# Seven norm sums folded on VectorE, the last tile of the down projection cut in two, and the order at two stage entries changed, in an eight-core decoder block

## The chip, the cores and the metric

The kernel runs on all eight cores of one Trainium2 chip. No core talks to another: each computes 2048 tokens of its own. The metric is the device time of the slowest core in microseconds (us).

## The reference

The reference is one decoder block over x of shape (2, 8192, 1024), in float32. Everything the kernel does is one of these lines:

```python
mod = c @ w_ada + b_ada                       # six vectors: sh1, sc1, gt1, sh2, sc2, gt2
h = rmsnorm(x, g_pre_mix) * (1 + sc1) + sh1
u_pool, u_x, u_b, u_c, z_a, z_b = split(h @ w_in)         # six slices of 1024
y_a = (window_mean(u_pool; 2, 4, 8, 16) - u_pool) @ w_pool * pool_scale
y_b = (u_b * dwconv3(u_c * u_x)) @ w_bout
merged = sigmoid(z_a) * y_a + sigmoid(z_b) * y_b
x = x + gt1 * rmsnorm(merged @ w_o, g_post_mix)
h = rmsnorm(x, g_pre_ffn) * (1 + sc2) + sh2
gate, val = split(dwconv3(h @ w_up))                      # 2 * 2816
x = x + gt2 * rmsnorm((gelu(gate) * val) @ w_down, g_post_ffn)
```

An rmsnorm needs, for each token, the mean of the squares of its 1024 features.

## The kernel before

**Layout.** Features lie on the 128 partitions, in eight chunks of 128; tokens run along the free axis. A core's 2048 tokens are two blocks (g = 0, 1) of 1024 tokens with a halo of 17 in front. A block is cut into three tiles of about 342 tokens (`TB`, L23). TensorE multiplies in bf16 into the eight PSUM banks. The banks go round in the order of `take` (L325): group number i waits until group i - 8 has been read out. So a late read-out stops TensorE eight groups on, even where the data of the next product is there.

**Stages of a block.** The first norm (called 1); the products P (pooling input) and ZA (first gate); UX, UC, UB (the convolution branch); ZB, BO and WO (second gate, its branch, output); norm 2 (after the mixer) and norm 3 (before the feed-forward part); `up` with the three taps, gelu and the product of the two halves (`GBUF`); `down`; norm 4 (after it). Four norms of three tiles in two blocks make 24 norm sums; the kernel calls `ones(which, g, n)` for norm `which`, block g, tile n.

**A norm sum.** ScalarE and VectorE write the squares of a tile's eight chunks in bf16 (`squares1` L590, `squares2`, `square3`, `squares4` L677, `square4` L1015). TensorE then runs eight matmuls against a 128x128 matrix that holds 1/1024 everywhere (`ones`, L359), which adds over chunks and partitions at once and leaves the mean in every partition. ScalarE turns it into the reciprocal root by Ln and Exp (`rs`, L566), and VectorE multiplies with it (`prenorm_x` L889, `postnorm` L979).

**The order.** Nothing plans at run time: each engine executes the order written in its part of `emit`, and waits on semaphores. Weights come through a ring of 13 buffers filled on the GpSimd queue; x and y move on the SyncE queue (`load`, `stream`, `store`, L1226 to L1264).

**Entry of the mixer, block 0** (VectorE L1065 to L1083, ScalarE L706 to L726). The last products P 6 and P 7 run while VectorE ends its window sums. It then runs `window_sums(g, 5)` whole, after that writes chunks 4 to 7 of the modulated h of three tiles (L1076), and masks the halo (`mask`). ScalarE writes chunks 0 to 3 (L714) and, tile by tile, reads out P 6 and P 7 (`u_evac`, L600), whose two buffers are those that `window_sums` 4 and 5 read. TensorE's next product is ZA 0 of tile 0.

**The switch of blocks** (TensorE L540 to L561, ScalarE L832 to L858, VectorE L1178 to L1201). While `down` of block 0 runs, the first norm of block 1 is made ready. Tile by tile x of block 1 is streamed into a buffer of one tile (`stream`, L1244 to L1249): the first when the last piece of `GBUF` is written, the next when `prenorm_x` of the tile before has read the buffer. `down` runs chunks 0 to 2 and then 3 for all tiles, and chunks 4 to 7 tile by tile (`TAILC` = 4). `ones(1, 1, 0)` stands behind down (3, 0), `ones(1, 1, 1)` behind the last product of tile 0, and `squares1(1, 1)` on ScalarE ahead of `squares4(0, 0)`.

**The end.** After the last `down` product TensorE sums tile 2, ScalarE makes the root, VectorE runs `postnorm4` in nine steps (L1022), and SyncE stores each chunk of tile 2 by itself, 171 KB each (L1256 to L1261).

## Time and profile before

| what | value |
|---|---|
| time, three runs | 1030.43, 1030.83 (median), 1121.62 us |
| the profiled execution: its time, its span | 1031.4 us, 1029.9 us |
| spans of the eight cores | 1021.1 to 1029.9 us, granted clock 0.979 to 0.993 |
| TensorE (PE) busy | 972.8 us, 94%, 6912 matmuls |
| VectorE (DVE) busy | 673.1 us, 65% |
| ScalarE (ACT) busy | 527.5 us, 51% |
| GpSimd (POOL) busy | 89.7 us, 9% |
| chain that ended last | PE 88%, DMA 4%, DVE 3% |

All times of the profile are from the start of the span of core 7, the slowest. A matmul's own duration (about 309 ns) is its latency; what it costs in a row of many is the distance of their starts. The granted clock is a share of full speed: 1.00 is 2.4 GHz and 0.50 is 1.2 GHz.

### The profile page before, as it was taken

The page shows a single profiled execution, that of the slowest core. Times are in us where ns is not written, and L with a number is a line of the kernel's source. Part 1 is how long each engine was busy: PE and PEld are TensorE (multiplying, and loading weights), DVE is VectorE, ACT ScalarE, POOL GpSimd, SP SyncE. Part 2 cuts the span into 40 slices and gives each one's busy share as a digit, 9 for nine tenths or more (in the row PEclk, how much of TensorE's full clock was granted, in tenths as well). Part 3 has the DMA queues.
Part 4 walks back from the last instruction along what each step waited for, and adds up shares of the span by engine and source line. Part 5 has one row for each costly group of instructions (what it writes and reads, how often), then busy time and mean ns, then how long its engine had stood idle before and what let it go on. Part 6 is the DMA issues. An engine that isn't in the chain of part 4 may idle for free.

```text
span 1029.9 us, 19582 instructions; the slowest of 8 cores (1021.1 to 1029.9 us)
## 1 busy us (share of the span) xinstructions
PE 972.8 (94%) x6912; PEld 645.9 (63%) x6912; DVE 673.1 (65%) x992; ACT 527.5 (51%) x969; POOL 89.7 (9%) x175
## 2 busy tenths in 40 slices
PE   2689999999999999999899999999999999999993
PEld 1456666666666666666566666666666666666661
DVE  4687354535755998994359775453575599899146
ACT  3453322235587887864445322223557788885131
POOL 3110211100101011001010010000010100000000
PEclk9789999999999999999899999999999999999997
DMA  9998699811764675318589929550186463331225
GB/s 226 170 171 140 96 173 157 131 20 22 110 116 59 110 115 86 57 29 161 128 134 222 221 39 164 87 83 1 22 121 105 70 109 52 56 58 30 43 41 123
DMA packets 29391, 104.44 MB, mean 101 GB/s; under 512 B 3312, under 2 KB 6512, under 8 KB 27760
## 3 DMA queue, kind: packets, MB, share of 16 engines
q0 software_dynamic: 24336, 86.06, 52.6%
q1 hardware_dynamic: 4960, 17.12, 6.5%
q8 instruction: 58, 0.95, 0.4%
q14 instruction: 37, 0.30, 0.1%
HBM read 176.57 MB, written 8.39 MB: 180 GB/s over the span
## 4 chain that ended last, share of the span: by engine, by line
PE 88%; DMA 4%; DVE 3%; issue 2%; ACT 1%; POOL 0%; DVEq 0%; ACTq 0%; SPq 0%; POOLq 0%
PE ps L347 75%; PE ps L415 13%; DMA ring<-w_ada 3%; DMA aS<-xT 1%; DVE aG L937 1%; DVE aT L898 1%; PE ps L355 1%; DVE aS L985 1%; ACT aH L595 0%; ACT L571 0%; DVE aS L974 0%; POOL aX L1216 0%; ACT aH L698 0%; ACT L617 0%; DVE aH L1076 0%
## 5 line engine op out<-in xcount | busy, mean ns | idle before, releaser
L347 PE MATMUL ps<-aH,ring 128*128 128x342 bf16 (+1 forms) x4416 | 660.4, 309 | 8.3 <-ACT aH L698 3.5
L347 PEld LDWEIGHTS ps<-aH,ring 128*128 128x128 bf16 x4416 | 428.6, 97 | 225.8 <-issue 9.0
L415 PE MATMUL ps<-aG,ring 128*128 128x342 bf16 (+1 forms) x1056 | 155.5, 309 | 0.0
L415 PEld LDWEIGHTS ps<-aG,ring 128*128 128x128 bf16 x1056 | 103.3, 98 | 51.1
L347 PE MATMUL ps<-aG,ring 128*128 128x342 bf16 x768 | 119.0, 307 | 2.8 <-ACT aS L617 2.3
L347 PEld LDWEIGHTS ps<-aG,ring 128*128 128x128 bf16 x768 | 74.0, 97 | 41.1 <-issue 4.1
L629 ACT ACTIVATE aS<-ps 128x342 f32<-128x342 f32 x156 | 62.4, 454 | 29.3 <-PE ps L347 29.1
L1107 DVE TENSOR_TENSOR aS<-ps,aS 128x342 f32<-128x342 f32 (+1 forms) x48 | 24.7, 515 | 53.9 <-PE ps L347 53.9
L937 DVE TENSOR_TENSOR aG<-aG 128x1040 f32<-128x1040 f32 (+3 forms) x40 | 49.5, 1237 | 14.1 <-ACT aG L600 11.6
L985 DVE TENSOR_TENSOR aS<-aS,aT 128x342 f32<-128x342 f32 (+1 forms) x96 | 48.2, 510 | 14.6 <-ACT aT L574 14.6
L617 ACT ACTIVATE aS<-ps 128x342 f32<-128x342 f32 x48 | 21.1, 458 | 68.5 <-PE ps L347 65.0
L629 ACT ACTIVATE aG<-ps 128x342 f32<-128x342 f32 x108 | 44.2, 455 | 22.5 <-PE ps L347 22.0
L1013 DVE COPY aS<-ps 128x342 f32<-128x342 f32 (+1 forms) x24 | 12.3, 512 | 66.3 <-PE ps L415 66.3
L753 ACT ACTIVATE aS<-ps 128x342 f32<-128x342 f32 (+1 forms) x48 | 21.9, 457 | 62.4 <-PE ps L347 62.4
L989 DVE SCALAR_TENSOR_TENSOR aX<-aS,der,aX 128x342 f32<-128x342 f32 (+1 forms) x96 | 53.7, 570 | 0.0
L347 PE MATMUL ps<-aH,ones 128*128 128x342 bf16 (+1 forms) x144 | 28.5, 348 | 23.8 <-ACT aH L595 19.2
L758 ACT ACTIVATE aS<-aS,prm_s 128x1026 f32<-128x1026 f32 x16 | 19.9, 1245 | 59.6 <-DVE aS L1107 59.6
L974 DVE TENSOR_TENSOR aS<-ps,aS 128x342 f32<-128x342 f32 x48 | 24.6, 513 | 34.8 <-PE ps L347 29.3
L1212 POOL DMA_DIRECT2D ring<-w_up x44 | 23.2, 528 | 274.4 <-PE ps L347 268.5
L1037 DVE SCALAR_TENSOR_TENSOR aS<-aS,prm_s 128x1024 f32<-128x1024 f32 x36 | 44.6, 1280 | 2.2 <-ACT aS L643 2.2
L1212 POOL DMA_DIRECT2D ring<-w_in x48 | 25.7, 544 | 221.5 <-PE ps L347 115.7
L1041 DVE SCALAR_TENSOR_TENSOR aS<-aS,prm_s 128x1024 f32<-128x1024 f32 x36 | 44.6, 1279 | 0.0
(88 smaller groups left out, 904.3 us busy)
## 6 DMA issues: line engine op xcount, KB each, us to landing
ring<-w_in POOLq DMA_DIRECT2D x48, 512.0 KB, 19.7
ring<-w_up POOLq DMA_DIRECT2D x44, 512.0 KB, 9.0
ring<-w_ada POOLq DMA_DIRECT2D x24, 512.0 KB, 21.6
ring<-w_down POOLq DMA_DIRECT2D x32, 352.0 KB, 5.1
yT<-aX SPq DMA_DIRECT2D x3, 1368.0 KB, 17.4
ring<-w_bout POOLq DMA_DIRECT2D x8, 512.0 KB, 10.8
ring<-w_o POOLq DMA_DIRECT2D x8, 512.0 KB, 7.8
aX<-xT POOLq DMA_DIRECT2D x2, 1368.0 KB, 15.3
```

The source lines that it names most:

```text
L347: m = e.matmul(ps[:, 0:cols], l, r, start=i == 0, stop=i == len(pairs) - 1)
L415: m = e.matmul(ps[:, 0:wide(n, XO)], wd(g, c, f), gb(f, n), start=f == 0, stop=f == NFF - 1)
L629: e.activation(part(RR[s][v], n, XM), bank("up", g, f, v, n)[:, 0:wide(n, XM)], AF.Copy).then_inc(*RE.on("up", g, f, v, n))
L753: e.activation(part(UX[c % 2], n, XV), bank("ux", g, c, n)[:, 0:wide(n, XV)], AF.Copy).then_inc(*UXE.on("ux", g, c, n))
L937: e.tensor_tensor(dst[:, lo:NT], src[:, lo:NT], src[:, lo - sh:NT - sh], ALU.add).then_inc(*PL.on(g, c, st))
L974: e.tensor_tensor(TMPB[i % 2][:, 0:w], bank("bo", g, n, c)[:, 0:w], SIGB[i % 4][:, 0:w], ALU.mult).then_inc(*BM.on("bo", g, n, c))
L985: e.tensor_tensor(ov(c), ov(c), rst[:, 0:w], ALU.mult).then_inc(*ON.on(which, g, n, c))
L989: e.scalar_tensor_tensor(x, ov(c - 1), der(scol + c - 1), x, ALU.mult, ALU.add).then_inc(*XR.on(which, g, n, c - 1))
L1037: e.scalar_tensor_tensor(a[:, :], r[:, 1:1 + NO], prm(C_FW + 44 + ch), a[:, :], ALU.mult, ALU.add).then_inc(*A1.on(g, f, v, 1))
L1041: e.scalar_tensor_tensor(a[:, :], r[:, 0:NO], prm(C_FW + ch), a[:, :], ALU.mult, ALU.add).then_inc(*A1.on(g, f, v))
L1107: e.tensor_tensor(part(VV[s], n, XV), bank("uc", g, c, n)[:, 0:wide(n, XV)], part(UX[s], n, XV), ALU.mult).then_inc(*VE.on("uc", g, c, n))
L1212: e.dma_start(out=RING[s][:, 0:cols], in_=dr[wname][b]).then_inc(*WL[s].on(tag, by=16))
```

## The change

Five edits:

1. For seven norm sums (`SUMMED`) VectorE adds the squares of the eight chunks (`sum_chunks`: one tensor_reduce over an access pattern with the chunk innermost, then a copy to bf16), and TensorE runs one matmul in place of eight.
2. In block 1, `down` of chunks 3 to 7 is run for tile 0, tile 1 and then for the two halves of tile 2 (171 tokens each). Norm 4 of the halves is made with operations over four chunks at once (`gate_last`, `norm_last`); the gate is multiplied in ahead of the root.
3. The last tile is stored in three DMAs: half one whole, half two in four chunks each. Their pieces are 684 bytes.
4. At the switch of blocks, `ones(1, 1, 1)`, the squares of both blocks, `prenorm_x` and `postnorm4` have other places.
5. At the first entry of the mixer, the modulated h of tile 0 and the mask come ahead of `window_sums(g, 5)`, and those of tiles 1 and 2 in its midst; ScalarE reads P 7 out only after the first two gates of tile 0.

The core of the diff (`whole(c, n)` maps a half back to tile 2 for chunks 0 to 2; the squares' and waits' names are adapted to it):

```diff
+LO = (0, 357, 699, 699, 870)
+HI = (357, 699, 1041, 870, 1041)
+LAST = (0, 1, 3, 4)
...
+SUMMED = ((1, 1, 0), (2, 0, 0), (2, 0, 1), (2, 1, 0), (2, 1, 1), (4, 0, 0), (4, 1, 0))
...
+                if (which, g, n) in SUMMED:
+                    e.wait_ge(*SUM.at(which, g, n))
+                    run(("ss", which, g, n), wide(n, first), [(ONES[:, :], sq4(0, n) if which == 4 else hv(0, n, first))])
+                    return
...
+            def down_last(g):
+                early = [(c, n) for c in range(3) for n in range(NTILE)][:8]
+                e.wait_ge(*GB.at(g, FS - 1))
+                for c, n in early:
+                    down(g, c, n, 0, FS)
+                e.wait_ge(*GB.at(g, NFF - 1))
+                for c, n in early:
+                    down(g, c, n, FS, NFF)
+                down(g, 2, 2)
+                for i, n in enumerate(LAST):
+                    for c in range(3, NCH):
+                        down(g, c, n)
+                        if i >= 1 and c == 4:
+                            ones(4, g, LAST[i - 1])
+                ones(4, g, LAST[-1])
...
                 for c in range(3, NCH - TAILC):
                     for n in range(NTILE):
                         down(g, c, n)
-                        if g + 1 < NG and (c, n) == (3, 0):
+                        if (c, n) == (3, 0):
                             ones(1, g + 1, 0)
                 for n in range(NTILE):
                     for c in range(NCH - TAILC, NCH):
                         down(g, c, n)
-                        if n == 0 and c == 7 and g + 1 < NG:
+                        if n == 1 and c == 4:
                             ones(1, g + 1, 1)
-                        if n >= 1 and c == 3 + n:
+                        if n >= 1 and c == 5:
                             ones(4, g, n - 1)
-                        if n == 2 and c == 6 and g + 1 < NG:
+                        if n == 2 and c == 6:
                             ones(1, g + 1, 2)
-                if g == NG - 1:
-                    ones(4, g, NTILE - 1)
...
+            def norms_last(g):
+                for c in range(3):
+                    for n in range(NTILE):
+                        evac4(g, c, n)
+                for i, n in enumerate(LAST):
+                    for c in range(3, NCH):
+                        evac4(g, c, n)
+                        if i >= 1 and c == 4:
+                            if i >= 3:
+                                e.wait_ge(*XR.at(4, g, LAST[i - 3], NCH - 1))
+                            rs(4, g, LAST[i - 1], RSB[(i - 1) % 2])
+                    squares4(g, n, LAST[i - 1])
+                e.wait_ge(*XR.at(4, g, 1, NCH - 1))
+                rs(4, g, LAST[-1], RSB[1])
...
                         if n == 0:
                             e.wait_ge(*PGR.at(g, 4))
-                            e.wait_ge(*PGR.at(g, 5))
                         u_evac(g, 6, n)
-                        u_evac(g, 7, n)
                     for p in range(4):
                         for n in range(NTILE):
                             for c in (2 * p, 2 * p + 1):
                                 if c == 0:
                                     e.wait_ge(*HD.at(1, g, NTILE - 1))
                                 sig_a(g, c, n)
+                            if p == 0 and n == 0:
+                                e.wait_ge(*PGR.at(g, 5))
+                                for m in range(NTILE):
+                                    u_evac(g, 7, m)
...
-                        if more and (c, n) == (2, 0):
+                        if (c, n) == (2, 0):
                             squares1(g + 1, 0)
-                        if more and (c, n) == (3, 0):
+                        if (c, n) == (3, 0):
                             rs(1, g + 1, 0, RSA[0])
                             prenorm_h(1, g + 1, 0, 0, 0)
                 for n in range(NTILE):
                     for c in range(NCH - TAILC, NCH):
                         evac4(g, c, n)
-                        if more and n == 0 and c == 6:
-                            squares1(g + 1, 1)
-                        if more and n == 2 and c == 4:
+                        if n == 2 and c == 4:
                             squares1(g + 1, 2)
-                        if n >= 1 and c == 3 + n:
+                        if n == 1 and c == 4:
+                            rs(1, g + 1, 1, RSA[1])
+                            prenorm_h(1, g + 1, 1, 0, 0)
+                        if n >= 1 and c == 5:
                             rs(4, g, n - 1, RSB[(n - 1) % 2])
-                        if more and n == 2 and c == 6:
+                        if n == 2 and c == 6:
                             rs(1, g + 1, 2, RSA[0])
-                    squares4(g, n)
-                    if more and n == 0:
-                        rs(1, g + 1, 1, RSA[1])
-                        prenorm_h(1, g + 1, 1, 0, 0)
-                    if more and n == 2:
+                    squares4(g, n, n - 1)
+                    if n == 0:
+                        squares1(g + 1, 1)
+                    if n == 2:
                         prenorm_h(1, g + 1, 2, 0, 0)
-                if not more:
-                    e.wait_ge(*XR.at(4, g, 0, NCH - 1))
-                    rs(4, g, NTILE - 1, RSB[0])
...
+            def sum_chunks(which, g, n):
+                e.wait_ge(*SQA.at(which, g, n))
+                if which != 1:
+                    e.wait_ge(*SQD.at(which, g, n))
+                if which == 4:
+                    out, a = sq4(0, n), SQ[:, 0:NCH * wide(n, XO)].rearrange("p (c t) -> p t c", c=NCH)
+                else:
+                    first = 0 if which == 1 else XM
+                    lo, hi = span(n, first)
+                    out, a = hv(0, n, first), H[:, :].rearrange("p (c t) -> p t c", c=NCH)[:, lo:hi, :]
+                t = (RSA if which == 1 else RSB)[n % 2][:, 0:HI[n] - max(LO[n], {1: 0, 2: XM, 4: XO}[which])]
+                e.tensor_reduce(t, a, mybir.AxisListType.X, ALU.add).then_inc(*SUM.on(which, g, n, "fp32"))
+                e.wait_ge(*SUM.at(which, g, n, "fp32"))
+                e.tensor_copy(out, t).then_inc(*SUM.on(which, g, n))
...
+            def shifted(n):
+                e.wait_ge(*FULL.at("p", 0, NCH - 1, n))
+                for c in range(4, NCH):
+                    m = e.tensor_scalar(hv(c, n, 0), xrs(n, c), der(c), mod(c), ALU.mult, ALU.add)
+                m.then_inc(*HD.on(1, 0, n))
...
+            def gate_last(g, n):
+                e.wait_ge(*SQA.at(4, g, n))
+                e.wait_ge(*SQD.at(4, g, n))
+                for c in range(NCH):
+                    e.wait_ge(*of_dn(g, c, whole(c, n)).at("dn", g, c, whole(c, n)))
+                w = HI[n] - LO[n]
+                for k in range(2):
+                    o = four(OF[:, :], k, LO[n] - XO, HI[n] - XO)
+                    gate = DER[:, 24 + 4 * k:28 + 4 * k].rearrange("p (c o) -> p c o", o=1).to_broadcast([128, 4, w])
+                    e.tensor_tensor(o, o, gate, ALU.mult).then_inc(*ON.on(4, g, n, k, "gate"))
+            def norm_last(g, n, rst):
+                w = HI[n] - LO[n]
+                root = rst[:, 0:w].rearrange("p (o t) -> p o t", o=1).to_broadcast([128, 4, w])
+                e.wait_ge(*RSY.at(4, g, n))
+                for k in range(2):
+                    o = four(OF[:, :], k, LO[n] - XO, HI[n] - XO)
+                    e.wait_ge(*ON.at(4, g, n, k, "gate"))
+                    e.tensor_tensor(o, o, root, ALU.mult).then_inc(*ON.on(4, g, n, k))
+                for k in range(2):
+                    o = four(OF[:, :], k, LO[n] - XO, HI[n] - XO)
+                    x = four(X[:, NCH * TB[2]:NCH * TB[3]], k, LO[n] - TB[2], HI[n] - TB[2])
+                    e.wait_ge(*ON.at(4, g, n, k))
+                    e.tensor_tensor(x, o, x, ALU.add).then_inc(*XR.on(4, g, n, 4 * k + 3))
+            def norms_last(g):
+                for c in range(3):
+                    for n in range(NTILE):
+                        evac4(g, c, n)
+                for i, n in enumerate(LAST):
+                    for c in range(3, NCH):
+                        evac4(g, c, n)
+                        if i == 1 and c == 4:
+                            postnorm4(g, 0)
+                        if i == 2 and c == 4:
+                            postnorm4(g, 1, 0, 5)
+                        if i == 3 and c == 4:
+                            gate_last(g, 3)
+                            norm_last(g, 3, RSB[0])
+                    square4(g, n, LAST[i - 1])
+                    if i == 0:
+                        sum_chunks(4, g, 0)
+                    if i == 2:
+                        postnorm4(g, 1, 5, NCH + 1)
+                gate_last(g, 4)
+                norm_last(g, 4, RSB[1])
...
-                    window_sums(g, 5)
-                    for n in range(NTILE):
-                        e.wait_ge(*FULL.at("p", g, NCH - 1, n))
-                        for c in range(4, NCH):
-                            m = e.tensor_scalar(hv(c, n, 0), xrs(n, c), der(c), mod(c), ALU.mult, ALU.add)
-                        m.then_inc(*HD.on(1, g, n))
-                        if n == 0:
-                            mask(1)
+                    shifted(0)
+                    mask(1)
+                    window_sums(g, 5, lambda st: shifted(st + 1) if st < 2 else None)
...
+                    if n < 2:
+                        sum_chunks(2, g, n)
...
+                        if (c, n) == (2, 2):
+                            sum_chunks(1, g + 1, 0)
+                        if (c, n) == (3, 0):
                             for k in range(NCH):
                                 prenorm_x(1, g + 1, 0, k, RSA[0], 0, 0)
                 for n in range(NTILE):
                     for c in range(NCH - TAILC, NCH):
                         evac4(g, c, n)
                         if n == 1 and c == 4:
-                            postnorm4(g, 0)
+                            for k in range(NCH):
+                                prenorm_x(1, g + 1, 1, k, RSA[1], 0, 0)
+                        if n == 1 and c == 6:
+                            postnorm4(g, 0, 0, 5)
                         if n == 2 and c == 5:
                             postnorm4(g, 1, 0, 4)
-                    square4(g, n)
-                    if more and n == 0:
-                        for k in range(NCH):
-                            prenorm_x(1, g + 1, 1, k, RSA[1], 0, 0)
+                    square4(g, n, n - 1)
+                    if n == 0:
+                        sum_chunks(4, g, 0)
+                    if n == 1:
+                        postnorm4(g, 0, 5, NCH + 1)
                     if n == 2:
                         postnorm4(g, 1, 4, NCH + 1)
-                    if more and n == 2:
+                    if n == 2:
                         for k in range(NCH):
                             prenorm_x(1, g + 1, 2, k, RSA[0], 0, 0)
-                if not more:
-                    postnorm4(g, 2)
...
-            lo, hi = span(2, XO)
-            for c in range(NCH):
-                e.wait_ge(*XR.at(4, 1, 2, c))
-                first = NCH * (lo - XO) + c * (hi - lo)
-                e.dma_start(out=yT[1][:, first:first + hi - lo],
-                            in_=xs(2, c, XO)).then_inc(*ST[2].on(*((1,) if c == NCH - 1 else (1, c)), by=16))
+            lo, hi = TB[2] - XO, TB[3] - XO
+            y3 = yT[1][:, NCH * lo:NCH * hi].rearrange("p (c t) -> p c t", c=NCH)
+            half = HI[3] - LO[3]
+            e.wait_ge(*XR.at(4, 1, 3, NCH - 1))
+            e.dma_start(out=y3[:, :, 0:half], in_=x3(2, XO)[:, :, 0:half]).then_inc(*ST[2].on(1, "a", by=16))
+            for c in (0, 4):
+                e.wait_ge(*XR.at(4, 1, 4, c + 3))
+                e.dma_start(out=y3[:, c:c + 4, half:],
+                            in_=x3(2, XO)[:, c:c + 4, half:]).then_inc(*ST[2].on(*((1,) if c == 4 else (1, c)), by=16))
```

## Rows read from the trace of the kernel before

**Rows 1.** Waits of TensorE (PE), whole span: total us, times, longest.

```profile
PE ps L347 <- ACT aH L595: 19.2, 2, 14.8
```

**Rows 2.** Timeline of PE, block 0: start, us, line, operands, count, idle before.

```profile
72.01 8.18 PE L347 MATMUL ps<-aH,ring 128*128 128x342 bf16 x35 [3.43 <-DVE aH L921]
...
478.52 1.38 PE L347 MATMUL ps<-aH,ones 128*128 128x357 bf16 x8
503.32 2.44 PE L347 MATMUL ps<-aH,ones 128*128 128x342 bf16 x8 [4.36 <-ACT aH L595]
...
546.80 3.51 PE L347 MATMUL ps<-aH,ring 128*128 128x342 bf16 x23 [1.37 <-ACT aG L600]
```

**Rows 3.** Busy time by 1 us windows: PE, PEld, DVE, ACT, POOL, clock, DMA, GB/s.

```profile
77.00:78.00 1.00, 1.00 (x6) 0.49 (x4) 0.90 (x2) 0.99 (x2) 0.00 (x0) 0.50 1.01 152
1002.00:1003.00 1.00, 1.00 (x9) 0.67 (x8) 0.00 (x0) 0.00 (x0) 0.00 (x0) 1.00 1.10 131
1018.00:1019.00 1.00, 0.00 (x0) 0.00 (x0) 1.00 (x3) 0.00 (x0) 0.00 (x0) 0.50 0.92 383
1025.00:1026.00 1.00, 0.00 (x0) 0.00 (x0) 0.00 (x0) 0.00 (x0) 0.00 (x0) 0.50 1.17 201
```

**Rows 4.** Timeline of PE, mixer and down of both blocks.

```profile
233.42 1.33 PE L347 MATMUL ps<-aH,ones 128*128 128x342 bf16 x8
273.29 1.32 PE L347 MATMUL ps<-aG,ring 128*128 128x342 bf16 x8 [1.33 <-ACT aS L617]
...
931.92 54.25 PE L415 MATMUL ps<-aG,ring 128*128 128x340 bf16 x374
1012.55 1.33 PE L347 MATMUL ps<-aQ,ones 128*128 128x342 bf16 x8 [1.72 <-DVE aQ L1020]
```

**Rows 5.** Timeline of VectorE (DVE), last tile of the kernel.

```profile
1016.35 0.94 DVE L985 TENSOR_TENSOR aS<-aS,aT 128x342 f32<-128x342 f32 x2
1022.66 1.06 DVE L989 SCALAR_TENSOR_TENSOR aX<-aS,der,aX 128x342 f32<-128x342 f32 x2
```

**Rows 6.** DMA issues of the tail: KB each, us from issue to landing.

```profile
yT<-aX SPq DMA_DIRECT2D x1, 1368.0 KB, 5.5
yT<-aX SPq DMA_DIRECT2D x8, 171.0 KB, 5.8
yT<-aX SPq DMA_DIRECT2D x1, 1360.0 KB, 12.1
```

**Rows 7.** DVE groups by shape: busy us, mean ns of one, idle before.

```profile
L985 DVE TENSOR_TENSOR aS<-aS,aT 128x342 f32<-128x342 f32 x80 | 40.3, 510 | 10.8 <-ACT aT L574 10.8
L1059 DVE TENSOR_SCALAR aH<-aS,der 128x342 bf16<-128x342 f32 x8 | 2.5, 394 | 0.0
L937 DVE TENSOR_TENSOR aG<-aG 128x1040 f32<-128x1040 f32 x16 | 19.8, 1236 | 11.6 <-ACT aG L600 11.6
L921 DVE TENSOR_TENSOR aH<-aH,tab_s 128x136 bf16<-128x136 bf16 x1 | 0.3, 301 | 0.1
```

**Rows 8.** Timeline of DVE, first entry of the mixer.

```profile
64.33 3.93 DVE L937 TENSOR_TENSOR aG<-aG 128x1040 f32<-128x1040 f32 x3
69.67 1.58 DVE L1076 TENSOR_SCALAR aH<-aS,der,mod 128x357 bf16<-128x357 f32 x4
```

**Rows 9.** Timeline of ScalarE (ACT), block 0.

```profile
64.53 2.42 ACT L714 ACTIVATE aH<-aS,mod,der 128x357 bf16<-128x357 f32 x4 [4.09 <-DVE ctf L1071]
...
473.35 3.24 ACT L595 ACTIVATE aH<-aS 128x357 bf16<-128x357 f32 x8 [1.20 <-DMA aS<-xT]
499.93 3.14 ACT L595 ACTIVATE aH<-aS 128x342 bf16<-128x342 f32 x8 [3.59 <-DMA aS<-xT]
```

**Rows 10.** Timeline of DVE, mixer of block 0.

```profile
229.59 0.52 DVE L1002 TENSOR_TENSOR aH<-aS 128x342 bf16<-128x342 f32 x1 [4.13 <-ACT aS L654]
264.52 1.91 DVE L898 TENSOR_TENSOR aT<-aX,aT 128x342 f32<-128x342 f32 x4 [4.12 <-ACT aT L574]
```

**Rows 11.** Chain of waits in time order: start us, us, what.

```profile
101.28 0.78 PE ps L355 x32
```

More of the change, by code:

```diff
@@ L104, in ring_plan, with whole @@
     return plan
+def whole(c, n):
+    return min(n, NTILE - 1) if c < 3 else n
 def final_group(tag):
@@ L173, in span @@
         def span(n, first):
-            return max(TB[n], first), TB[n + 1]
+            return max(LO[n], first), HI[n]
         def wide(n, first):
@@ L362, in ones @@
                     e.wait_ge(*SQD.at(which, g, n))
-                first = {1: 0, 2: XM, 3: XM, 4: XO}[which]
                 run(("ss", which, g, n), wide(n, first),
@@ L830, in _ @@
                 gelu(g, NFF - 1)
-                more = g + 1 < NG
                 e.wait_ge(*GB.at(g, NFF - 1))
+                if g == NG - 1:
+                    norms_last(g)
+                    continue
                 for c in range(NCH - TAILC):
@@ L1182, in _ @@
                         evac4(g, c, n)
-                        if more and (c, n) == (3, 0):
+                        if (c, n) == (2, 2):
+                            sum_chunks(1, g + 1, 0)
+                        if (c, n) == (3, 0):
                             for k in range(NCH):
```

39 lines of the change are left out of this document (25 added, 14 removed).

## The prediction

> **What bounds the kernel now.** TensorE is busy 94% of the span, so I read its waits first, then its timeline around each, and for each the engine that ended it. Its largest wait, 14.8 of 19.2 us, is the load of x at the start [rows 1], which no edit touches. Four others matter. At the first entry of the mixer it stands 3.43 us until the halo mask is written, and then runs at 1.2 GHz until 78.0 [rows 2, 3]. At the switch of blocks it stands 4.36 us for the squares of block 1's tile 1, and 1.37 us at 546.80 for a read-out [rows 2]. In each mixer it stands once for a gate's read-out, 1.33 us in block 0 [rows 4]. At the end it stands 1.72 us for the last squares, and after its last matmul VectorE works alone until 1023.7, then only DMAs run [rows 4, 5, 6].
>
> A saved matmul counts only if no such wait follows that is tied to something else: a wait tied to a chain that does not move grows by what was saved.
>
> **Prices.** A matmul of about 341 columns costs 54.25 / 374 = 0.145 us [rows 4], so one sum in place of eight saves 1.02. At 1.2 GHz the 35 matmuls of 8.18 us [rows 2] give (8.18 - 6.0) / 0.145 = 15 at full clock and 20 in 6.0 us, 0.29 each: a cold stretch costs half its length.
>
> No reduce stands in the trace. A VectorE operation on two float32 tensors takes 0.510 us at 342 elements and 1.236 at 1040, 1.04 ns an element [rows 7]; 2736 elements would take 0.51 + 2394 x 0.00104 = 3.0 us. Short innermost runs cost nothing extra: the mask over 8 runs of 17 took 0.301 us [rows 7]. I take 3.0; the low end is 2.5 (overlap of neighbours), the high end 6.0, as if each element were handled twice, since no row excludes it. The copy to bf16 is put at 0.39 as L1059 [rows 7] plus 0.1 for its wait: 3.5 us for a folded sum.
>
> A matmul of 171 columns is bounded by 0.145 / 2 = 0.073 and by the straight line from the one-column ones, 0.78 / 32 = 0.024 [rows 11], to 0.145: 0.085. These carry a weight load each, so weight loads set no floor here; I take 0.075, as columns dominate. In 220 of them that is +0.5 us on TensorE, at most +2.7. The Trainium skill (TensorE: Matmul & The Clock Gate, Back-to-back issue gap) gives about 81 ns for pairs of load and matmul at 128 columns, so it would ask for at least 1.3 us more than my 0.075.
>
> **Entry of block 0.** Now TensorE could start ZA at 72.01 - 3.43 = 68.58. After: VectorE shifts tile 0 from 64.33 (1.58 us, as [rows 8]); ScalarE's four end at 66.95 [rows 9]; the mask ends at 67.3. The wait goes. What is late next: P 7's read-outs stand behind `window_sums(g, 5)`, which now holds two shifts in its midst: 67.3 + 5.34 (64.33 to 69.67, [rows 8]) + 3.0 = 75.6. ScalarE reads out by 76.0. The second ZA of tile 1 is the eighth group after P 7 tile 0, so TensorE does 24 matmuls, stands from 72.1 to 76.0 and, as after the stalls of 3.43 and 4.36, goes cold. Before, matmul 24 ended at 78.0 + 3 x 0.145 = 78.4. After: 76.0 plus half of a cold stretch of 5 us = 78.5. Zero; -2.4 if the clock holds, +0.6 if cold for 6.
>
> **Mixers.** `sum_chunks(2, g, 0)`: squares end at 229.59 + 0.52 = 230.1 [rows 10], the fold at 233.7, TensorE arrives at 233.42 [rows 4]. It waits 0.3 and saves 1.02: -0.7. The branch products queued behind on VectorE come 3.5 us late, but their banks are needed eight groups, 9 us, on. `sum_chunks(2, g, 1)` lies in the 4.12 us in which VectorE idles before 264.52 [rows 10], waiting for norm 3's root: no cost. But the 1.33 us stall at 273.29 [rows 4] hangs on that root's chain, so the 1.02 saved there only lengthens it to 2.35. Two blocks: -1.4. Stalls of 1.3 to 1.7 kept the clock, those from 3.43 lost it; should 2.35 lose it, +2 each, the bound.
>
> **The switch.** The eight squares end at 473.35 + 3.24 = 476.6 [rows 9]. The fold of 2856 elements ends at 480.3, where TensorE arrived at 478.6 [rows 2]: it stands 1.7 and saves 1.07, so it is 0.6 late, and the root 0.8. With that the stream of tile 1 starts 0.8 late. It shares the DMA engines with the ring's loads, and the bytes are the same in all, so I let it land 0.4 late: squares of tile 1 end at 499.93 + 3.14 + 0.4 = 503.4 [rows 9]. TensorE now does down (4, 1) first, 3.2 us: seven products after 480.5 are 154 x 0.145 = 22.3, arrival 502.9. It waits 0.6, not 4.36. `squares4(0, 0)` now fills the time in which ScalarE waited for that DMA; its fold on VectorE ends by 504.6, needed at 507.9. From 480.5 on: 14 products (308 x 0.145 = 44.7), 26 sum matmuls (3.8, one already spent), 0.6: the end of `down` comes at 529.5, before at 536.0. The 1.37 us stall behind it hangs on VectorE's chain from the last read-out, which has the same length as before (postnorm split 4 and 5, then `prenorm_x`), so it stays. The gain is 4.36 + half of a 4.8 us cold stretch + 2.0 for 14 matmuls fewer - 1.7 - 0.6 = **-6.4**. Low end -3, if the stream lands 3 us later and the clock falls again; high end -7.3. The ring's loads of block 1 on the GpSimd queue come earlier with the products; SyncE's first store comes 1 us later, needed 100 us on.
>
> **The tail.** TensorE's end of `down` stays near 1010.9 (-1.02, +0.5, +0.6 for the half's sum). VectorE now bounds. `down` of chunk 3 starts at 931.92 + 198 x 0.145 = 960.7; 220 products, the folded sum and 44 half products end at 996.1, the sum of tile 1 and its root at 998.6; nine postnorm steps 7.5, read-outs and squares of half one 1.2, its four-chunk operations (six of 684 elements, 0.87, 0.79 apart) 4.9: 1012.1. Read-outs and squares of half two 1.1, sum and root 1.8, four operations 3.3: **1018.3**, before 1022.66 + 1.06 = 1023.7 [rows 5]. But the DMAs follow. Half one's store is issued at 1012.1 and moves from 1013.0; three stores make 2048 pieces of 684 bytes, 128 an engine, where before it was 64 an engine of 1368. A piece of 1368 took 16 x 1368 / 201 = 109 ns, one of 1360 at 1002 166 ns, long rows at 383 GB/s 57 ns for the same bytes [rows 3]. So 52 to 109 ns are fixed, and 684 bytes cost 81 to 138; I take 100, nearer to the same DMAs at the same place: 1013.0 + 12.8 = 1025.8; before, the DMAs ended at 1028.1, 1.8 ahead of the span's end. With the same 1.8: 1027.6, so -2.3; ends -4.7 and +6.
>
> **Sum.** 0 - 1.4 - 6.4 - 2.3 = -10.1. The profiled execution took 1031.4 (span 1029.9), so 1021.3; it stands 0.6 above the median of 1030.83, so **1020.7**.
>
> **Rivals.**
> - *The pieces cost the same whatever their size* (0.10). At 166 ns [rows 3] the stores end at 1013.0 + 21.2 = 1034.2, span 1036.0: the tail loses 6.1, total 1029.1. Against: eight such stores at the same place ran faster.
> - *Pieces of 684 bytes at full rate* (0.13). The long-row store landed in 5.5 us, 3.2 of them bytes at 430 GB/s [rows 6]; 350 KB would land in 3.1, end 1018.3 + 3.1 + 0.8 = 1022.2: tail -7.7, total 1015.3. The Trainium skill (DMA: Bandwidth & Descriptors, Specifications) puts line rate at 512 bytes and above; by that rule this is the case. The trace disagrees: 131 and 201 GB/s at over 1300 bytes against 383 [rows 3], hence its small chance.
> - *The switch stalls again* (0.13): the stream lands late, TensorE stands over 3 us at `ones(1, 1, 1)` and goes cold. The switch gives -3: 1024.1.
> - *Slower: the reduce takes 6 us* (0.09). It decides from 3.3 us, where TensorE waits in the mixers for more than it saves. 3.0 more at `ones(1, 1, 0)`, 3.0 at each `ones(2, g, 0)`, 2.7 in each later mixer stall (VectorE's idle 4.12 no longer holds it), 1.7 at `ones(4, 1, 0)`: +16.1, 1036.8; with cold stretches up to 1044. For: nothing in the trace. Against: the mask's row.
>
> **Numbers.** The forecast has 0.55, its own range 1016 to 1026. Two per cent, about what a measurement of this kernel tells from no change, is 20.6 us: faster needs under 1010.2, slower over 1051.4. No case lies there; both need several at once: 0.03 each, 0.94 within. The range 1014 to 1029.5 leaves out the slow reduce, part of the first rival and the extremes.
>
> **What would show it.** Right: the reduce near 3.0 us; a PE stall near 3.9 us with another releaser (ScalarE's read-out) at the first entry; no stall above 1 us at `ones(1, 1, 1)`; the mixer stall near 2.3; half tiles' matmuls 75 ns apart; VectorE's last operation 4 to 6 us earlier against the last `down` product, and DMAs busy to the end. Wrong: a reduce above 3.3 us, a cold stretch behind 500, DMAs that end within 3 us of VectorE, or an entry that keeps its clock.

## The result, and the profile after

The changed kernel takes 1034.75 us (median of five runs, 1033.88 to 1035.59), the kernel before 1030.83 on the same chip. The ratio is 1.0038, with a 95% interval of 1.0022 to 1.0054, so it is 4 us slower, not 10 us faster. (Runs in which one die showed a lower clock, as the one of 1121.62 us, are left out of every ratio and of the experiments' medians.) The profiled execution took 1034.62 us, its span is 1033.1.

First the operation that the change is made of. These are the groups of VectorE's instructions by shape (count, busy us, mean ns of one, idle time before):

```profile
L933 DVE TENSOR_REDUCE aT<-aH 128x342 f32<-128x2736 bf16 x4 | 20.2, 5050 | 0.6 <-ACT aH L700 0.3
L933 DVE TENSOR_REDUCE aT<-aQ 128x340 f32<-128x2720 bf16 x2 | 9.7, 4874 | 0.2
L933 DVE TENSOR_REDUCE aT<-aH 128x357 f32<-128x2856 bf16 x1 | 5.2, 5227 | 5.5 <-ACT aH L628 5.5
L935 DVE CAST aH<-aT 128x342 bf16<-128x342 f32 x4 | 1.4, 360 | 0.4
```

The reduce takes 5.05 us, not 3.0. With its copy a folded sum takes 5.5 us, not 3.5. TensorE's waits name the copy as the releaser of its largest new loss (total us, times, longest):

```profile
PE ps L359 <- DVE aH L935: 13.1, 5, 5.7
PE ps L359 <- ACT aG L633: 5.4, 2, 4.0
PE ps L359 <- ACT aS L650: 4.3, 2, 2.2
```

Its timeline tells where (start, us, instruction, count, idle time before):

```profile
77.30 6.21 PE L359 MATMUL ps<-aH,ring 128*128 128x342 bf16 x24 [4.01 <-ACT aG L633]
...
237.37 0.31 PE L359 MATMUL ps<-aH,ones 128*128 128x342 bf16 x1 [2.36 <-DVE aH L935]
...
268.20 0.31 PE L359 MATMUL ps<-aH,ones 128*128 128x342 bf16 x1 [1.46 <-DVE aH L935]
...
277.66 1.32 PE L359 MATMUL ps<-aG,ring 128*128 128x342 bf16 x8 [2.18 <-ACT aS L650]
...
451.06 31.99 PE L431 MATMUL ps<-aG,ring 128*128 128x340 bf16 x220
488.79 0.46 PE L359 MATMUL ps<-aH,ones 128*128 128x357 bf16 x1 [5.74 <-DVE aH L935]
489.04 23.96 PE L431 MATMUL ps<-aG,ring 128*128 128x342 bf16 x154
...
549.79 16.56 PE L359 MATMUL ps<-aH,ring 128*128 128x342 bf16 x112 [1.38 <-ACT aG L633]
...
938.00 51.06 PE L431 MATMUL ps<-aG,ring 128*128 128x340 bf16 x352
989.80 0.30 PE L359 MATMUL ps<-aQ,ones 128*128 128x340 bf16 x1 [0.74 <-DVE aQ L935]
...
1004.03 8.36 PE L431 MATMUL ps<-aG,ring 128*128 128x171 bf16 x110
1012.22 0.78 PE L359 MATMUL ps<-aQ,ones 128*128 128x171 bf16 x8
```

A stretch by stretch ledger of core 7 against core 7 before follows from such starts. Before the mixers the kernel is 1.4 us later; 1.3 of that stands already at the first product (36.53 before, 37.85 after), which waits for a load that no edit touches, and 0.1 is the entry. `down` of block 0 begins 4.4 us later (446.7 before), so its mixer costs 2.9. The 1.38 us stall behind `down` comes 3.0 later [rows 2], so the switch gives back 1.4. `down` of block 1 begins 6.1 us later [rows 4]: 3.1 for its mixer. From there to the end of the span it is 95.1 us, before 98.0: the tail gains 2.9. The sum is +3.2, and the spans differ by 1033.1 - 1029.9 = 3.2.

One core is a thin base for such a ledger, since some stretches differ from core to core. These are the medians of all eight cores in the same two profiles:

| stretch, us | before (least to most) | after (least to most) |
|---|---|---|
| start of the first product | 36.6 (36.0 to 37.6) | 37.3 (36.4 to 38.8) |
| entry: first product of P to the first with operand `aT` | 44.6 (44.1 to 45.4) | 46.0 (44.9 to 46.5) |
| rest of block 0 to its `down`, with the mixer | 364.8 (on all) | 367.7 (on all) |
| switch, to the end of the stall behind `down` | 99.1 (95.7 to 100.3) | 97.8 (95.6 to 98.7) |
| block 1 to its `down`, with the mixer | 385.1 (on all) | 388.9 (388.2 to 391.1) |
| tail, to the end of the span | 96.5 (94.6 to 98.1) | 94.0 (92.7 to 95.1) |

Core 7 of the kernel before had the longest entry and nearly the longest tail. So over the cores the entry costs 1.4 us, not 0.1, and the tail gains 2.4.

At the switch the two other engines show why 5.74. ScalarE, then VectorE:

```profile
479.51 3.24 ACT L628 ACTIVATE aH<-aS 128x357 bf16<-128x357 f32 x8 [2.99 <-DMA aS<-xT]
```

```profile
482.86 5.23 DVE L933 TENSOR_REDUCE aT<-aH 128x357 f32<-128x2856 bf16 x1 [5.54 <-ACT aH L628]
488.19 0.35 DVE L935 CAST aH<-aT 128x357 bf16<-128x357 f32 x1
```

The squares begin 6.2 us later than at [rows 9], 1.6 more than TensorE, which arrives at 488.79 - 5.74 = 483.05 where it was 478.52: on this core the stream of x landed later. It was issued in step with TensorE (at 470.6, before at 466.2) and took 8.8 us to land, before 7.0. Behind the stall the clock is down until 492, and at the end the stores run at these rates (windows of 1 us; the columns are those of [rows 3]):

```profile
490.00:491.00 1.00, 1.00 (x5) 0.50 (x4) 0.00 (x0) 0.99 (x2) 0.00 (x0) 0.50 1.04 176
...
1022.00:1023.00 1.00, 0.00 (x0) 0.00 (x0) 1.00 (x2) 0.00 (x0) 0.00 (x0) 0.50 1.22 107
...
1024.00:1025.00 1.00, 0.00 (x0) 0.00 (x0) 1.00 (x2) 0.00 (x0) 0.00 (x0) 0.50 0.29 29
1025.00:1026.00 1.00, 0.00 (x0) 0.00 (x0) 0.00 (x0) 0.00 (x0) 0.00 (x0) 0.50 0.80 221
...
1027.00:1028.00 1.00, 0.00 (x0) 0.00 (x0) 0.00 (x0) 0.00 (x0) 0.00 (x0) 0.50 1.21 109
```

In the full windows a piece of 684 bytes takes 16 x 684 / 107 = 102 ns. The first window of a store is faster, so the 64 pieces an engine of half two, moved from some 1025.2 to 1030.4, take about 81 ns each on average. Between the two halves the DMAs stand for most of a microsecond.

### The profile page after: what moved, and what is told of

Same layout as the page of the kernel before. It is cut to its first block, busy times and chain, and to the rows that moved or that the text cites. A ratio compares the mean times of both kernels' runs of the same rounds, so it can differ in the third digit from the quotient of the medians.

```text
span 1033.1 us, 19788 instructions; the slowest of 8 cores (1030.4 to 1033.1 us)
## 1 busy us (share of the span) xinstructions
PE 966.1 (94%) x6981; PEld 646.8 (63%) x6981; DVE 711.7 (69%) x1006; ACT 529.3 (51%) x980; POOL 89.9 (9%) x175
## 4 chain that ended last, share of the span: by engine, by line
PE 83%; DVE 7%; DMA 4%; issue 3%; ACT 2%; POOL 0%; DVEq 0%; ACTq 0%; SPq 0%; POOLq 0%
PE ps L359 72%; PE ps L431 10%; DVE aT L933 3%; DMA ring<-w_ada 3%; DMA aS<-xT 1%; PE ps L367 1%; DVE aT L964 0%; DVE aS L1053 0%; DVE aG L1003 0%; ACT aH L628 0%; DVE aG L1293 0%; DVE aS L1042 0%; DVE aH L1116 0%; DVE aS L1105 0%; DVE aS L1109 0%
## 5 line engine op out<-in xcount | busy, mean ns | idle before, releaser
L431 PE MATMUL ps<-aG,ring 128*128 128x342 bf16 (+2 forms) x1166 | 156.4, 296 | 0.0
L431 PEld LDWEIGHTS ps<-aG,ring 128*128 128x128 bf16 x1166 | 109.1, 98 | 45.9
L359 PEld LDWEIGHTS ps<-aG,ring 128*128 128x128 bf16 x768 | 73.8, 97 | 42.9 <-issue 6.3
L662 ACT ACTIVATE aG<-ps 128x342 f32<-128x342 f32 x108 | 44.2, 455 | 22.3 <-PE ps L359 21.8
L1053 DVE TENSOR_TENSOR aS<-aS,aT 128x342 f32<-128x342 f32 (+1 forms) x88 | 44.3, 510 | 13.5 <-ACT aT L607 13.4
L359 PE MATMUL ps<-aH,ones 128*128 128x342 bf16 (+1 forms) x109 | 22.4, 349 | 32.8 <-ACT aH L628 15.0
L1057 DVE SCALAR_TENSOR_TENSOR aX<-aS,der,aX 128x342 f32<-128x342 f32 (+1 forms) x88 | 49.3, 571 | 0.0
L1105 DVE SCALAR_TENSOR_TENSOR aS<-aS,prm_s 128x1024 f32<-128x1024 f32 x36 | 44.6, 1282 | 2.2 <-ACT aS L676 2.2
L1109 DVE SCALAR_TENSOR_TENSOR aS<-aS,prm_s 128x1024 f32<-128x1024 f32 x36 | 44.6, 1282 | 0.0
L617 ACT ACTIVATE aH<-aT,mod,der 128x342 bf16<-128x342 f32 (+1 forms) x54 | 32.7, 669 | 22.8 <-DVE aT L964 22.6
L1042 DVE TENSOR_TENSOR aS<-ps,aS 128x342 f32<-128x342 f32 x48 | 24.5, 511 | 27.4 <-PE ps L359 22.3
```

Of the source, the lines that this page charges most:

```text
L359: m = e.matmul(ps[:, 0:cols], l, r, start=i == 0, stop=i == len(pairs) - 1)
L431: m = e.matmul(ps[:, 0:wide(n, XO)], wd(g, c, f), gb(f, n), start=f == 0, stop=f == NFF - 1)
L617: a = e.activation(hv(c, n, first), TT[c % 3][:, 0:wide(n, first)], AF.Identity, bias=mod(shcol + c), scale=der(acol + c))
L662: e.activation(part(RR[s][v], n, XM), bank("up", g, f, v, n)[:, 0:wide(n, XM)], AF.Copy).then_inc(*RE.on("up", g, f, v, n))
L1053: e.tensor_tensor(ov(c), ov(c), rst[:, 0:w], ALU.mult).then_inc(*ON.on(which, g, n, c))
L1057: e.scalar_tensor_tensor(x, ov(c - 1), der(scol + c - 1), x, ALU.mult, ALU.add).then_inc(*XR.on(which, g, n, c - 1))
```

## The experiments

The theory: the order, the half tiles and the stores do what was forecast, and the reduce alone is dearer. The first rival: the new order is at fault. A second question goes with it: is the reduce dear as an operation, or through the way in which it reads?

**Without folds.** The change, with every sum done by eight matmuls again.

```diff
-SUMMED = ((1, 1, 0), (2, 0, 0), (2, 0, 1), (2, 1, 0), (2, 1, 1), (4, 0, 0), (4, 1, 0))
+SUMMED = ()
...
 def sum_chunks(which, g, n):
+    if (which, g, n) not in SUMMED:
+        return
```

> The changed kernel with all 24 norm sums back at eight matmuls each; its orders at the entry and the switch, the halves of the last tile and the three stores stay. Theory (the reduce of 5 us, twice the price in the sum, is what cost the time): the mixers fall back to the waits of before, the switch has neither its 4.36 us stall nor the 5.7 us one, the tail keeps its gain: about 1022 us, 0.8 to 1.0% faster than before. Rival (the new orders cost the time themselves, by work put ahead of what TensorE waits for): 1031 to 1034 us.

Measured: 1025.6 us, ratio 0.9939 (0.9922 to 0.9957). The folds cost (1.0038 - 0.9939) x 1031 = 10 us; the rest of the change gains 6. The 1.31 us gate stall is back at its old length, and at `ones(1, 1, 1)` TensorE waits:

```profile
505.49 2.26 PE L359 MATMUL ps<-aH,ones 128*128 128x342 bf16 x8 [2.13 <-ACT aH L628]
507.54 4.14 PE L431 MATMUL ps<-aG,ring 128*128 128x342 bf16 x22
```

Eight matmuls in 2.26 and 22 in 4.14 us, where 22 at full clock take 3.35: after this stall of 2.13 us the clock fell. The expectation had no stall here; over the eight cores it is 0.3 to 2.1 us. With it and a dearer entry (next run) the kernel is 0.6% faster than before, not the 0.8 to 1.0% expected.

**The old entry too.** The kernel above, with the order of window sums, tile shifts and read-outs at the first entry as before.

```diff
-shifted(0)
-mask(1)
-window_sums(g, 5, lambda st: shifted(st + 1) if st < 2 else None)
+window_sums(g, 5)
+for n in range(NTILE):
+    shifted(n)
+    if n == 0:
+        mask(1)
...
-if p == 0 and n == 0:
-    e.wait_ge(*PGR.at(g, 5))
-    for m in range(NTILE):
-        u_evac(g, 7, m)
...
 (ScalarE) e.wait_ge(*PGR.at(g, 4))
+          e.wait_ge(*PGR.at(g, 5))
         u_evac(g, 6, n)
+        u_evac(g, 7, n)
```

> As e1_no_folds, and the first entry of the mixer in its old order too; so only the switch's order, the halves and the stores differ from before. Theory (the entry only moves the stall from the mask to the read-out of P 7): within 1 us of e1_no_folds, about 1022 us. Rival (the entry's order gains or loses): 2 us or more from e1_no_folds.

Measured: 1024.13 us, 0.9927 (0.9910 to 0.9945). The 3.45 us stall at the entry is back. The intervals of the two kernels overlap, but the eight cores of each profile tell them apart: with the old order the median entry is 44.4 us here, 44.6 in the kernel before, and 43.6 to 44.8 in all seven executions that have it; with the new order it is 45.4 in the kernel above, 46.0 in the changed one, and 45.4 to 46.0 in all four. So the new entry costs about 1 us, where 0 was forecast.

**The mixers' folds alone.** The kernel before, with the four folds of norm 2.

```diff
+SUMMED = ((2, 0, 0), (2, 0, 1), (2, 1, 0), (2, 1, 1))
...
 (VectorE) square2(g, n)
+if n < 2:
+    sum_chunks(2, g, n)
...
 (TensorE) def ones(which, g, n):
+    if (which, g, n) in SUMMED:
+        e.wait_ge(*SUM.at(which, g, n))
+        run(("ss", which, g, n), wide(n, first), [(ONES[:, :], hv(0, n, first))])
+        return
```

> The kernel before with the four folds of norm 2 alone, nothing else changed. Theory: each block loses 1.5 us at the first fold, 0.5 at the second and 1.0 at the gate's read-out behind it, as the traces of before and after differ: 3.0 a block, about 1037 us (+0.6%). Rival (TensorE's seven matmuls less are worth what they seem, the loss came from elsewhere): 1027 to 1031 us.

Measured: 1041.21 us, 1.0092 (1.0075 to 1.0108): these four folds alone cost 9.5 us, where 6 were expected. Its timeline of TensorE (core 4, the slowest):

```profile
235.74 0.31 PE L348 MATMUL ps<-aH,ones 128*128 128x342 bf16 x1 [2.36 <-DVE aH L885]
235.88 1.93 PE L348 MATMUL ps<-aG,ring 128*128 128x342 bf16 x8
237.61 2.43 PE L348 MATMUL ps<-aH,ring 128*128 128x342 bf16 x8
...
268.25 0.31 PE L348 MATMUL ps<-aH,ones 128*128 128x342 bf16 x1 [1.46 <-DVE aH L885]
...
277.69 1.32 PE L348 MATMUL ps<-aG,ring 128*128 128x342 bf16 x8 [2.16 <-ACT aS L623]
```

The waits grow by 2.36 + 1.46 + 2.16 - 1.33 = 4.65 and two sums save 2.04: +2.6 a block. The same stall of 2.36 us as in the changed kernel is followed here by groups of 1.93 and 2.43 us where 1.33 is the rule, +1.7. Block 1 does the same (2.45 us, then 2.24 and 2.13). That makes 2 x 4.3 = 8.6 of the 9.5; the falls of the clock are what the expectation lacked.

**Ten operations by themselves.** The kernel before, with ten operations of VectorE behind its last one, each waiting for the one ahead. `R8` is the change's own pattern over H, `B2` a buffer of 2736 elements read in a row. The first four:

```diff
+one(e.tensor_reduce(O[:, 0:342], R8, AX, ALU.add), 0)
+one(e.tensor_reduce(O[:, 0:342], B2.rearrange("p (t c) -> p t c", c=8), AX, ALU.add), 1)
+one(e.tensor_reduce(O[:, 0:342], X[:, 0:2736].rearrange("p (t c) -> p t c", c=8), AX, ALU.add), 2)
+one(e.tensor_reduce(O[:, 0:38], B2.rearrange("p (t c) -> p t c", c=72), AX, ALU.add), 3)
...
```

> The kernel before with ten VectorE operations behind its last one, each waited for, to read prices from the trace; its total time says nothing. Reduce of 8 chunks with stride (as in the change), the same count contiguous in bf16, contiguous in float32, 38 groups of 72, 1368 groups of 2, and half the count. Theory A (a fixed price per element handled, whatever the layout): all five of 2736 elements take 5.0 us and the half 2.6. Theory B (the stride of bf16 costs): the contiguous ones take 3.0. Theory C (each output costs some cycles beside its elements): 38 groups take 3.0 us, 342 groups 5.0, 1368 groups 12 or more. Adds of bf16 tensors, 1368 elements strided and contiguous, 684, 342: 1.5 us for 1368 if bf16 gives nothing, 0.8 if it goes at double rate.

Measured, in VectorE's timeline:

```profile
1023.95 5.01 DVE L1213 TENSOR_REDUCE aG<-aH 128x342 f32<-128x2736 bf16 x1
1029.06 3.00 DVE L1214 TENSOR_REDUCE aG<-aG 128x342 f32<-128x2736 bf16 x1
1032.17 3.00 DVE L1215 TENSOR_REDUCE aG<-aX 128x342 f32<-128x2736 f32 x1
1035.28 3.00 DVE L1216 TENSOR_REDUCE aG<-aG 128x38 f32<-128x2736 bf16 x1
...
1043.17 0.87 DVE L1221 TENSOR_TENSOR aG<-aH 128x1368 bf16<-128x1368 bf16 x1
```

The first has the change's own pattern, from chunk to chunk; the second reads the same number of elements in a row. 5.01 against 3.00: the reading is dear, not the operation. For elements in a row the prediction's line, 0.51 + 2394 x 0.00104 = 3.0, was exact. And bf16 added to bf16, run by run, takes 0.87 us for 1368 elements, 0.52 for 684 and 0.34 for 342. That is 0.52 ns for each further element, half of float32's 1.04 [rows 7].

**The forecast's price.** The change, with the reduce over neighbours in time (runs of 9, 10 or 17) in place of the eight chunks: same number of elements read, same waits. It leaves out the norm's sum: what it adds up is something else.

```diff
+k = {340: 10, 342: 9, 357: 17}[wide(n, {1: 0, 2: XM, 4: XO}[which])]
+a = a.rearrange("p t c -> p c t").rearrange("p c (u v) -> p c u v", v=k)
...
 e.tensor_reduce(t, a, mybir.AxisListType.X, ALU.add)
```

> The changed kernel with the seven reduces over as many elements of the same buffers, but in contiguous runs of 9, 10 or 17 tokens in place of the eight chunks that lie a pitch apart; what comes out is not the norm's sum (this leaves the right sums out), the waits and all else are the change's. Theory (the strided read of bf16 is the cause): each reduce takes 3.0 us as predicted, the mixer waits shrink to 0.3 and 0, the time falls to what my sum gave, within 3 us of 1022. Rival (my sum was wrong elsewhere too): above 1026 us.

Measured: 1024.69 us, 0.9925 (0.9908 to 0.9941), 7.7 us under the kernel before, for 10.1 forecast. Its reduces of 2736 elements take 3003 ns, and its stalls stand nearly where the prediction put them:

```profile
236.39 0.31 PE L359 MATMUL ps<-aH,ones 128*128 128x342 bf16 x1 [0.30 <-DVE aH L939]
...
274.87 1.32 PE L359 MATMUL ps<-aG,ring 128*128 128x342 bf16 x8 [1.98 <-ACT aS L650]
...
483.44 0.31 PE L359 MATMUL ps<-aH,ones 128*128 128x357 bf16 x1 [3.20 <-DVE aH L939]
483.60 12.60 PE L431 MATMUL ps<-aG,ring 128*128 128x342 bf16 x86
```

0.30 for 0.3, 1.98 for 2.35, 3.20 for 1.7. The last is that of the slowest core, where the stream of x took 8.4 us to land; the eight cores stand 0.7 to 3.2 us, median 2.0. After 3.20 us of standing the clock holds (86 matmuls in 12.60 us, 0.147 each). Between this kernel and the changed one lie some 2 us in each of seven reduces (2.05 in the four of the mixers), and 0.0113 x 1031 = 11.7 us of time.

**Another way to fold.** The change, with three additions of halves in bf16, in place, instead of reduce and copy; then the same with the old entry.

```diff
-e.tensor_reduce(t, a, mybir.AxisListType.X, ALU.add).then_inc(*SUM.on(which, g, n, "fp32"))
-e.wait_ge(*SUM.at(which, g, n, "fp32"))
-e.tensor_copy(out, t).then_inc(*SUM.on(which, g, n))
+for k in (4, 2, 1):
+    m = e.tensor_tensor(a[:, 0:k, :], a[:, 0:k, :], a[:, k:2 * k, :], ALU.add)
+    if k > 1:
+        m.then_inc(*SUM.on(which, g, n, k))
+        e.wait_ge(*SUM.at(which, g, n, k))
+m.then_inc(*SUM.on(which, g, n))
```

> The changed kernel with its seven folds made otherwise: in place of the reduce and its copy, three bf16 adds in place (chunks 0 to 3 plus 4 to 7, then 2, then 1). From the probe they take 0.87 + 0.52 + 0.34 us and two waits of 0.1, 2.0 us in all against 5.5. Theory (the order and the folds are sound, only the fold's price was wrong): the first mixer fold is ready ahead of TensorE and saves 1.0 a block, the stall ahead of ones(1, 1, 0) shrinks from 5.7 to 1 or less, the rest as in e1_no_folds: 1020 to 1023 us, 1.0% faster than before. Rival (VectorE's extra work costs beside the waits that I see): no faster than e1_no_folds.

> As e4_tree with the first entry of the mixer in its old order. Theory: the best of all so far, 0.5 to 1.5 us below e4_tree, about 1021 us. Rival: the same as e4_tree.

Measured: with the new entry only two runs can be compared, of 1023.1 and 1023.6 us, and there is no ratio. With the old entry 1022.6 us, 0.9898 (0.9882 to 0.9914), **the lowest ratio of all and faster than both kernels.** Its interval still touches two others, those of the kernel with neither the folds nor the new entry and of the one with short reduces. Its three additions take 874, 518 and 342 ns, 1.7 us in all against 5.4 for reduce and copy. The timeline of the version with the old entry:

```profile
273.81 1.32 PE L359 MATMUL ps<-aG,ring 128*128 128x342 bf16 x8 [1.98 <-ACT aS L650]
...
480.47 0.31 PE L359 MATMUL ps<-aH,ones 128*128 128x357 bf16 x1 [1.27 <-DVE aH L930]
...
503.87 1.32 PE L359 MATMUL ps<-aH,ones 128*128 128x342 bf16 x8 [0.84 <-ACT aH L628]
```

No stall is left at the mixers' sums, and both at the switch are short. The gate stall is 1.98, not 1.33: as forecast, part of what is saved ahead of it is lost in it.

**Which distance costs.** The kernel before, with nine operations behind its end. They read a buffer at other distances between elements that follow one another, and do the same with a copy and an addition.

```diff
+one(e.tensor_reduce(O[:, 0:342], cols(H, 342), AX, ALU.add), 1)
+one(e.tensor_reduce(O[:, 0:342], cols(H, 352), AX, ALU.add), 2)
...
+one(e.tensor_copy(OB3, cols(H, 1041)), 5)
+one(e.tensor_copy(OB[:, :], H[:, 0:2736]), 6)
+one(e.tensor_tensor(OB3, cols(H, 1041), cols(H, 1040), ALU.add), 7)
...
```

> The kernel before with nine VectorE operations behind its last one; its total time says nothing. Each handles 2736 elements as 342 groups of 8. Theory 1 (a bf16 element whose neighbour in the read lies apart costs a full word read, 1.8 ns): reduces of stride 2, pitch 342, 352 and 1024 elements all take 5.0 us, the float32 one at pitch 342 takes 5.0 too. Theory 2 (only the pitch counts, by which part of the memory the words fall in): stride 2 takes 3.0 and the pitches differ among themselves. Copy and add over the same pitch: with theory 1 they slow down as well (copy 5.0 against 1.5 contiguous, add 5.0 against 1.6).

Measured, in VectorE's timeline:

```profile
1025.92 2.99 DVE L1215 TENSOR_REDUCE aG<-aH 128x342 f32<-128x2736 bf16 x1
1029.02 5.02 DVE L1216 TENSOR_REDUCE aG<-aH 128x342 f32<-128x2736 bf16 x1
1034.13 4.73 DVE L1217 TENSOR_REDUCE aG<-aH 128x342 f32<-128x2736 bf16 x1
...
1043.80 4.75 DVE L1219 TENSOR_REDUCE aG<-aX 128x342 f32<-128x2736 f32 x1
1048.66 2.62 DVE L1220 COPY aG<-aH 128x2736 bf16<-128x2736 bf16 x1
1051.38 0.87 DVE L1221 COPY aG<-aH 128x2736 bf16<-128x2736 bf16 x1
```

4 bytes between neighbours are free (2.99), 684 bytes cost 2.0 us, 704 and 2048 cost 1.7, in float32 too. A copy pays as well (2.62 for 0.87), and an addition with both inputs so read takes 5.07 for 1.58. Theory 1 fails by the first row: with every second element read the reduce takes 2.99 us, not 5.0. Type and operation don't decide; distance does, and between 4 and 684 bytes it was open where. So the last one asks that alone:

```diff
+src = a[:, 0:8 * n].rearrange("p (a c s) -> p a s c", c=8, s=s)
+e.tensor_reduce(dst, src, mybir.AxisListType.X, ALU.add).then_inc(*PRB.on(k))
...
+one(1, H, 4, 340)
+one(2, H, 6, 342)
+one(3, H, 9, 342)
```

> The kernel of before, with ten more VectorE operations behind its last one; each is a reduce of 342 sums over eight elements (2720 elements in the second one, 2736 in the others), and each waits for the one ahead. Only the distance between elements that follow one another differs: bf16 at 4, 8, 12, 18, 36, 76 and 342 bytes, then float32 at 8, 12 and 24 bytes. The output is the reference's. Known so far: bf16 at 4 bytes 2.99 us, at 684 bytes 5.02, at 704 and 2048 bytes 4.73; float32 at 4 bytes 3.00, at 1368 bytes 4.75. Theory L (lines): memory hands over a short line of bytes at a time, and an element that lies in another line than the one ahead costs extra. Then the price rises in steps between 4 and some 36 bytes, is the same in bytes for both types, and is near 4.7 from there on; float32 at 24 bytes takes as long as bf16 at 18 to 36. The page SBUF - State Buffer of the Trainium skill (Door 1: The DMA port swizzle) states lines of 16 bytes with at least two accesses a line for full rate: by that rule 4 and 8 bytes take 3.0 us, 12 bytes lies between, 18 bytes and more take the slow price. Theory F (far): only a distance of hundreds of bytes costs, since the address leaves a large block at each step. Then 4 to 76 bytes all take 3.0 us, and so do the three of float32; 342 bytes takes 3.0 or 4.7. Theory L is held likelier (0.7).

Measured, for bf16 at 8, 12 and 76 bytes and float32 at 12 and 24, in VectorE's timeline:

```profile
1041.21 2.99 DVE L1209 TENSOR_REDUCE aG<-aH 128x340 f32<-128x2720 bf16 x1
1044.30 3.79 DVE L1209 TENSOR_REDUCE aG<-aH 128x342 f32<-128x2736 bf16 x1
...
1058.13 4.73 DVE L1209 TENSOR_REDUCE aG<-aH 128x342 f32<-128x2736 bf16 x1
...
1070.90 3.78 DVE L1209 TENSOR_REDUCE aG<-aX 128x342 f32<-128x2736 f32 x1
1074.79 5.00 DVE L1209 TENSOR_REDUCE aG<-aX 128x342 f32<-128x2736 f32 x1
```

bf16 at 4 bytes takes 3.00, at 18 and 36 bytes 4.86 and 4.87, at 342 bytes 4.73; float32 at 8 bytes 3.00. So the price depends on bytes, not on type, and rises between 8 and 18 of them: theory L. The Trainium skill (SBUF — State Buffer, Door 1: The DMA port swizzle) states that SBUF has lines of 16 bytes, that an access in another line than the one ahead pays extra, and that two accesses a line are needed for full rate; the runs agree: 8 bytes free, 12 between, 18 and more dear. The same passage puts the free stride at 4 float32 or 8 bf16. There the runs differ: 12 bytes, 3 float32 or 6 bf16, already cost 0.8 us. That the lines are the cause is argued from this agreement, and the 0.3 us between the dear distances (4.73 at 342 bytes, 5.02 at 684) don't follow from them.

## Why the prediction failed

**The step that failed is the reduce's price**, in "Prices": 3.0 us, measured 5.05, a term of the sum that was mis-sized. The mechanism around it was right in the main, as the kernel with reduces of 3.0 us shows: 7.7 of the 10.1 us forecast. The row on which "short innermost runs cost nothing" rested [rows 7] is a mask over 8 runs of 17 neighbouring elements; 16 of 17 steps go to a neighbour. The change's reduce takes its steps in the other direction: each goes to the next chunk, 2082 bytes away in H. The row speaks of run length, the change has no runs at all.

Stretch by stretch, against the kernel before, the medians being those of the eight cores:

| stretch, us | forecast | core 7 | median | median with short reduces |
|---|---|---|---|---|
| entry | 0 | +0.1 | +1.4 | +0.9 |
| mixer, block 0 | -0.7 | +2.9 | +2.9 | -0.9 |
| switch | -6.4 | -1.4 | -1.3 | -5.6 |
| mixer, block 1 | -0.7 | +3.1 | +3.8 | -0.5 |
| tail | -2.3 | -2.9 | -2.4 | -1.1 |

(The kernel with short reduces was profiled on another chip. There the kernel before with nine operations behind its end takes 44.6, 364.8, 99.4 and 385.1 us for the first four, so the comparison holds; for the tail it can't be made.)

*The rival.* The high end of 6.0 did hold the price, and the slow reduce stood among the rivals with 0.09. Its slope, 16.1 us for 3.0 us of reduce, 5.4 for one, is near the measured 11.7 / 2.05 = 5.7. Its point of decision, 3.3 us, doesn't follow from the prediction's own numbers: at the first mixer sum a wait of 0.3 against 1.02 saved is used up at 3.7. Between the two measured kernels, 7.7 us gained at 3.0 and 4 lost at 5.05, a straight line crosses zero near 4.4 us (an estimate).

*Mixers.* The first sum's wait was to be 0.3 and is 2.36, 2.06 more, the reduce. The second was to vanish in VectorE's 4.1 us of idle time; 5.5 us don't fit, 1.46 is left. The gate stall of 2.35 came as 2.18.

*Switch.* On core 7 TensorE stands 5.74 us in place of 1.7. Of the 4.0 more, 2.1 are the reduce (5.23, with the short one 3.13), and the remaining 1.9 mostly the stream. That is no effect of the change: from issue to landing the stream took 5.7 to 8.5 us on the eight cores before and 5.8 to 8.8 after. The step had read a term that scatters from one core. Over the cores the wait is 2.8 to 5.7, median 4.0, and 2.0 with short reduces. On core 7 the clock then falls, and 154 matmuls take 23.96 us where 22.3 would do, 1.7 more. No stall came at `ones(1, 1, 1)`, 0.6 less: 4.0 + 1.7 - 0.6 = 5.1, the difference but for 0.1.

*Entry.* The stall of 3.9 us with another releaser came: 4.01, released by ScalarE's read-out. The price of zero is a second, smaller miss. It set a new cold stretch of 5 us against core 7's old one, in which 48 matmuls took 10.07 us, 2.9 more than the 7.1 at full clock. Core 7 was the highest of the eight: the median is 8.7, 1.6 more. After the change 24 matmuls take 6.4 us (median) where 3.7 would do, 2.7 more, behind a stall 0.6 longer.

*Tail.* VectorE ends 7.1 us behind the last product of `down`, before 12.9. The half tiles' matmuls take (1012.22 - 1004.03) / 110 = 74.5 ns for 75. The Trainium skill's 81 ns at 128 columns (TensorE: Matmul & The Clock Gate, Back-to-back issue gap) is no floor here, as 171 columns took less. Pieces of 684 bytes take 102 ns for 100 in the full windows, 81 on average, so neither of the two rivals on the stores came. By the rule on line rate from 512 bytes (the Trainium skill, DMA: Bandwidth & Descriptors, Specifications) they would have run as the long rows did; the trace gives 107 GB/s to their 383. That the total came so near is in part luck. The stores ran faster on average than costed, but the DMAs are not busy to the end, and behind the last of them the span goes on for 2.7 us, not 1.8. In the other five kernels with this tail it takes 94.9 to 95.9 us (medians), only 0.6 to 1.6 less than in the profile of the kernel before. The halves were not run apart from the order, so the tail's share rests on the ledger.

Two slips in the working change nothing: by its own count matmul 24 is the fourth behind 78.0, not the third, and at 138 ns a piece the tail's bad end is +2.6, as +6 belongs to the rival's 166 ns.

What stays open: why the stream of x lands 3 us apart from core to core, and what the halves and the stores each give to the tail.
